# One decoder layer step: prompt attention as one pipeline over eight heads, the conv result parked in HBM, and two transposes of p in the decode

## The chip, the core and the metric

The kernel runs on one core of a Trainium2 chip. The metric is the device time of one execution in microseconds. TensorE (PE), VectorE (DVE), ScalarE (ACT), GpSimd (POOL) and SyncE (SP, which here only issues DMAs) each run their own queue in order and meet at semaphores.

## What is computed

The reference is one layer for a prompt of 1024 tokens and for 8 sequences that decode one token each over a paged past of 8192 tokens. All data are fp32. What matters here, cut from it:

```python
mod = (silu(c) @ w_ada + b_ada)                       # shifts, scales, gates
u = x * (1 + sc_a) + sh_a
h, gb, gc, cq, ckv, kr = split(u @ w_in)              # 3 x 512, 384, 256, 32
conv_out = gb * conv3(gc * h)                         # 512 channels
q = rms_norm(cq) @ w_uq                               # 8 heads x (64 + 32 rotary)
latent, k_rope = rms_norm(ckv), rope(kr)
k_nope, v = latent @ w_uk, latent @ w_uv              # prompt: 8 heads x 64
o = softmax(causal((q_nope @ k_nope + q_rope @ k_rope) * SM)) @ v
x = layer_norm(ALPHA * x + (1 + g_a) * (concat(conv_out, o) @ w_o))
x = layer_norm(ALPHA * x + (1 + g_f) * ffn(x * (1 + sc_f) + sh_f))
```

The decoded tokens attend in latent space: q_nope @ w_uk against the past latents, softmax, the weighted latents, then w_uv.

## The kernel before

Large products run in fp32r in three passes: each operand is split into a high part (an fp32r copy made by ACT) and a low part (the rest, made by DVE), and split_passes gives hi x hi, hi x lo, lo x hi. An all-engine barrier (end_stage) stands between stages. The stages in order: modulation and the samples' projection, decode (phase_decode, L408), modulation of x, the low-rank projection, conv (phase_conv), prompt attention (phase_prompt_attention, L1093), output projection with the first norm (phase_output_projection, L1624), FFN, second norm.

Decode works in 16 units (half of a sequence's past each) of four latent tiles. POOL fetches the tiles with indirect DMAs into 12 buffers (RAW); a buffer is free again when PE has weighed it (L484). DVE transposes them (L576), PE scores the unit (L472), the maximum over a head's tokens goes over PE and DVE to ACT, ACT takes exp into p_sb with every column four times over (L545), PE turns p_sb with eight transposes (L505), and ACT copies it to pT with four instructions (L555). PE's queue has the next unit's score between turning p and the weighing that needs pT.

Conv leaves its result in Mc (mix_conv, fp32r high and low part) in SBUF; phase_output_projection reads it as the first half of its eight k blocks, Ma (mix_attn) as the second. In conv a channel group k ends with the lower part of its last piece (L1088).

Prompt attention runs over four pairs of heads, the first written out and the other three in a loop. In a pair the weights are split, then all projections of the pair run: four q jobs of 9 matmuls x 512 columns (L1307), two k jobs of 6 (L1317), eight v tiles of 6 x 128 columns (L1329), each copied by ACT and its lower part made by DVE; the rotary part goes DVE, POOL (L1203), ACT, POOL. Then come 16 max units, one for each head and block of 128 queries: hi parts alone, up to 1024 columns in two of four PSUM banks, read by DVE's reduce_max (L1474) into a column of top. A row job (L1355) turns four of these columns into a row of 512 with four fp32 matmuls, and ACT writes it negated as the 97th row of QT (L1263); KT has ones there, so a score comes out less its running maximum. The main loop then takes 24 score blocks of 128 keys x up to 512 queries: score(n) on PE (L1368, with a mask matmul on the diagonal), exp(n) on ACT (L1250), hi(n-1) on ACT (L1257), lo(n-1) on DVE (L1479), weigh(n-4) on PE (L1381). Two PSUM banks hold scores. In the loop DVE takes a step's max unit before that step's lo. V has a 65th column of ones, so the 65th row of the weighed block is the denominator. A finished group of 512 queries is copied by ACT (L1270), its denominators are turned into four columns by PE (sums, L1392), inverted by DVE (L1484), spread over 64 partitions by PE (spread, L1400), multiplied by DVE (L1491), and split into Ma by ACT (L1275) and DVE (L1498). A pair's loop ends when its last group is done; PE's next projections wait for the next weights' split (L1447).

In the output projection, PE needs the high and low part of w_o's first column block (L1823) before its first matmul (L1732); SP loads w_o in eight pieces of 512 KB through two buffers.

## Time and profile before

| | us |
|---|---|
| median of 3 runs (1937.18 to 1940.99) | 1938.16 |
| the profiled execution, its own time | 1942.31 |
| its span, first to last instruction | 1940.3 |
| PE busy in the span | 1633.5 |
| DVE, ACT, POOL busy | 919.4, 487.0, 214.2 |
| mean granted TensorE clock, of full speed | 0.898 |
| attention stage, from the first instruction of it to its end | 597.7 to 961.4 |
| decode: first latent fetch to last weighing | 90.8 to 320.8 |

The sum of the prediction is made against the profiled execution (1942.31 us: the span of 1940.3 and 2.0 around it), which is 4.15 us above the median of the runs. The times in rows are us from the start of the span. A busy share is an average over stages with different limits, so the stage that changes is read by itself: the windows give each engine's busy time in a stretch with the granted clock, the waits and the timeline say what an engine stood for.

### The profile page before, as it was taken

What the parts mean: (1) busy time and instruction counts of PE and PEld (TensorE: products, weight loads), DVE (VectorE), ACT (ScalarE), POOL (GpSimd) and SP (SyncE); (2) the same over time, 40 slices, a digit from 0 to 9 for tenths busy, and PEclk for the clock granted to TensorE, in tenths of its full rate; (3) what the DMA queues carried; (4) which work ended last, traced back from release to release, by engine and by line L of the source; (5) the groups of instructions that cost most, each with busy time, mean ns of one, the idle gap of its engine ahead of it and who ended that gap; (6) DMA issues with size and microseconds to landing.
All of it is one profiled execution on the core that took longest, in us unless ns stands there. A gap on an engine that the chain in (4) does not pass through costs nothing. (4 is left out here: it accounts for less than half of the span.)

```text
span 1940.3 us, 28269 instructions
## 1 busy us (share of the span) xinstructions
PE 1633.5 (84%) x11240; PEld 1439.6 (74%) x11240; DVE 919.4 (47%) x1626; ACT 487.0 (25%) x960; POOL 214.2 (11%) x183
## 2 busy tenths in 40 slices
PE   4658886597996879788799469999999999999981
PEld 1234443497995667666598369999999999999981
DVE  1388884633326455445426834334424433442337
ACT  0012222322112435353423321111121111112123
POOL 0133432000002020202004400000000000000006
PEclk8879887598998788797999689999999999999995
DMA  9699994301211000000132131121121112112013
GB/s 379 268 367 379 367 362 136 111 19 50 55 33 33 1 15 1 14 0 0 43 98 83 60 105 59 33 65 32 32 65 38 59 32 65 32 32 65 1 66 132
DMA packets 112188, 183.70 MB, mean 95 GB/s; under 512 B 17606, under 2 KB 87118, under 8 KB 100844
## 3 DMA queue, kind: packets, MB, share of 16 engines
q1 hardware_dynamic: 97852, 101.98, 16.4%
q0 software_dynamic: 12480, 76.11, 10.1%
q10 hardware_dynamic: 1776, 4.51, 0.6%
q8 instruction: 55, 0.90, 0.2%
q14 instruction: 25, 0.20, 0.0%
HBM read 172.31 MB, written 10.21 MB: 94 GB/s over the span
## 5 line engine op out<-in xcount | busy, mean ns | idle before, releaser
L1947 PE MATMUL ps<-mix_conv,wf_hl 128*128 128x384 f32 (+1 forms) x1584 | 272.6, 321 | 11.4 <-DVE wf_hl L1972 11.4
L1947 PE MATMUL ps<-mix_attn,wf_hl 128*128 128x384 f32 (+1 forms) x1584 | 271.0, 320 | 0.0
L1947 PEld LDWEIGHTS ps<-mix_conv,wf_hl 128*128 128x128 f32 x1584 | 255.3, 189 | 11.5 <-DVE wf_hl L1972 11.5
L1947 PEld LDWEIGHTS ps<-mix_attn,wf_hl 128*128 128x128 f32 x1584 | 253.7, 188 | 0.0
L1961 PE MATMUL ps<-hid,wd_hl 128*128 128x384 f32 (+1 forms) x1584 | 249.9, 319 | 0.0
L1961 PEld LDWEIGHTS ps<-hid,wd_hl 128*128 128x128 f32 x1584 | 248.8, 188 | 0.0
L1987 DVE TENSOR_TENSOR h<-ps,gate 128x384 f32<-128x384 f32 (+1 forms) x66 | 34.0, 515 | 321.5 <-PE ps L1947 321.5
L2002 DVE TENSOR_TENSOR acc<-ps,acc 128x384 f32<-128x384 f32 (+1 forms) x240 | 123.7, 516 | 93.4 <-PE ps L1961 93.4
L576 DVE STREAM_TRANSPOSE lat_T<-lat_raw 128x2048 f32<-128x2048 f32 x64 | 146.7, 2295 | 36.3 <-DMA lat_raw<-in_cache_latent,idx_l 36.0
L1018 PE MATMUL ps<-U,wc_hl 128*128 128x384 f32 (+1 forms) x864 | 138.6, 324 | 8.7 <-DVE wc_hl L1032 8.7
L1018 PEld LDWEIGHTS ps<-U,wc_hl 128*128 128x128 f32 x864 | 138.4, 191 | 8.9 <-DVE wc_hl L1032 8.9
L1616 POOL TENSOR_TENSOR ln_y<-ln_y,ln_g 128x1024 f32<-128x1024 f32 (+3 forms) x18 | 38.1, 2118 | 966.0 <-ACT ln_y L1606 965.8
L1927 ACT ACTIVATE hid<-h 128x384 fp32r<-128x384 f32 (+1 forms) x66 | 32.4, 491 | 258.1 <-DVE h L1987 258.1
L1368 PE MATMUL ps<-QT,KT 97*128 97x512 f32 (+3 forms) x288 | 80.9, 396 | 5.9 <-ACT QT L1263 5.9
L472 PE MATMUL ps<-lat_T,q_block 128*32 128x256 f32 x1024 | 65.3, 412 | 23.2 <-DVE lat_T L576 23.2
L1474 DVE TENSOR_REDUCE top<-ps 128x1 f32<-128x128 f32 (+3 forms) x64 | 48.3, 756 | 67.2 <-PE ps L1344 65.8
L1381 PE MATMUL ps<-PT,V 128*65 128x512 f32 (+3 forms) x288 | 67.9, 352 | 14.5 <-ACT o_raw L1270 14.5
L458 POOL DMA_INDIRECT lat_raw<-in_cache_latent,idx_l x64 | 64.2, 1003 | 111.5 <-PE ps L484 102.0
L1479 DVE TENSOR_TENSOR PT<-prob,PT 128x512 fp32r<-128x512 f32 (+1 forms) x96 | 52.6, 555 | 50.3 <-ACT PT L1257 50.1
L1917 ACT ACTIVATE wd_hl<-wd_raw 128x1024 fp32r<-128x1024 f32 x22 | 23.1, 1052 | 197.0 <-PE ps L1961 197.0
L472 PEld LDWEIGHTS ps<-lat_T,q_block 128*32 128x32 f32 x1024 | 33.6, 119 | 51.0 <-issue 33.9
L1368 PEld LDWEIGHTS ps<-QT,KT 97*128 97x128 f32 x288 | 56.6, 222 | 19.6 <-issue 8.3
(313 smaller groups left out, 2268.1 us busy)
## 6 DMA issues: line engine op xcount, KB each, us to landing
w_ada_sb<-in_w_ada SPq DMA_DIRECT2D x24, 1024.0 KB, 12.3
wf_raw<-in_w_gate SPq DMA_DIRECT2D x22, 512.0 KB, 4.0
wf_raw<-in_w_up SPq DMA_DIRECT2D x22, 512.0 KB, 5.3
wd_raw<-in_w_down SPq DMA_DIRECT2D x22, 512.0 KB
wc_raw<-in_w_in SPq DMA_DIRECT2D x24, 256.0 KB, 3.2
x_nat<-in_x_prompt SPq DMA_DIRECT2D x4, 1024.0 KB, 8.3
wo_raw<-in_w_o SPq DMA_DIRECT2D x8, 512.0 KB, 4.0
ln_x<-in_x_prompt SPq DMA_DIRECT2D x8, 512.0 KB, 5.2
```

The source lines that it names most:

```text
L458: pool.indirect_dma_start(raw[:, r].rearrange("p i d -> p (i d)"), None, lat_rows_d, bass.IndirectOffsetOnAxis(ap=idx_l[:, n // 8, g:g + 1 ...
L472: last = pe.matmul(ps[32 * j:32 * j + 32, PSC[u % 2], 0:256].rearrange("p (i t) -> p i t", t=32), qblk[:, u // 2, c, :], x, start=c == 0, ...
L576: dve.transpose(latT[:, n % TSL].rearrange("p i c t -> p (i c t)"), raw[:, n % RAW].rearrange("p i d -> p (i d)")).then_inc(lat_turned, 1)
L1018: last = pe.matmul(ps[:, u % 6, 0:tn], w, x, start=j == 0, stop=j == 3 * KD - 1)
L1368: last = pe.matmul(ps[:, 4 + n % 2, q0:], k, q, start=j == 0, stop=j == 2 and not diagonal)
L1381: last = pe.matmul(ps[0:VD + 1, 6, q0:], v, p, start=kb == 0 and j == 0, stop=n in LAST and j == 2)
L1474: dve.reduce_max(top[:, u:u + 1], flat[:, 1024 * (u % 2):1024 * (u % 2) + (qb + 1) * P], AX_X).then_inc(top_out, 1)
L1479: dve.tensor_tensor(PT[:, n % NPT, 1, q0:], prob[:, n % NPR, q0:], PT[:, n % NPT, 0, q0:].bitcast(F32), ALU.subtract).then_inc(pt_lo, 1)
L1616: eng.tensor_tensor(y, y, self.g[0:rows, cols], ALU.mult).then_inc(scaled, 1)
L1947: last = pe.matmul(ps[:, 2 * (q % 2) + g, 0:tn], a, x, start=j == 0, stop=j == 3 * KD - 1)
L1961: last = pe.matmul(ps[:, 4 + q % 4, 0:tn], a, x, start=j == 0, stop=j == 5)
L2002: dve.tensor_tensor(at, ps[:, 4 + q % 4, 0:tn], at, ALU.add).then_inc(added, 1)
```

## The change

Decode: p_sb holds each column once (256 instead of 1024), so PE turns it with two transposes; ACT picks pT out of the result with 16 instructions of 64 columns instead of four of 256. The factor 0.25 on the sums falls away. The latent tiles get a thirteenth buffer.

Conv: Mc is written to HBM (mix_scratch) by POOL, one channel group after the other, and the stage ends when all four have landed. In the output projection POOL reads it back, PE takes the attention half of the k blocks first and waits for Mc in the very first column block only. The room of Mc holds KT during attention.

Attention: no loop over pairs but one run of 96 blocks (12 a head) with the same two score banks and the same lag of four. The projections, max units and row jobs of the next head are side jobs, listed in AT for each step S; they go through a ring of four PSUM banks (job i waits until job i-4 has been read). A unit of more than 512 keys is two jobs. Q, K and V have two sets of buffers. In a step PE does score(S), the side jobs, weigh(S-4); ACT exp(S), hi(S-1), the side jobs of S-1; DVE lo(S-1), then the side jobs of S-1, then a weight split, then out. A row job puts its four fp32 matmuls into four column groups (rows 0, 32, 64, 96 of a bank), and ACT writes the row with four instructions. V has a block of 64 columns of ones between the two heads' values, so a weighed block holds 64 rows of values and 64 equal rows of denominators; out() on DVE takes the reciprocal of 64 x 512 and multiplies. ACT writes the high part of Ma, POOL the low part. POOL also writes the ones and zeros of KT, V and QT before PE starts.

```diff
-RAW, TSL = 12, 7
+RAW, TSL = 13, 7
...
-        p_sb = sb("p_sb", [P, 2, 8, 4, 32])
+        p_sb = sb("p_sb", [P, 2, 256])
...
-                    for i in range(8):
-                        last = pe.transpose(ps[:, PT + i // 4, (i % 4) * P:(i % 4 + 1) * P],
-                                            p_sb[:, u % 2, i].rearrange("p r t -> p (r t)"), ident[:])
+                    for b in range(2):
+                        last = pe.transpose(ps[:, PT, b * P:(b + 1) * P], p_sb[:, u % 2, b * P:(b + 1) * P], ident[:])
...
-                        act.activation(p_sb[:, u % 2], ps[:, PSC[u % 2], 0:256].rearrange("p (i t) -> p i t", t=32).unsqueeze(2).to_broadcast([P, 8, 4, 32]), ACT.Exp, bias=negm[:, u % 2:u % 2 + 1],
+                        act.activation(p_sb[:, u % 2], ps[:, PSC[u % 2], 0:256], ACT.Exp, bias=negm[:, u % 2:u % 2 + 1],
...
-                        for r in range(4):
-                            part = slice(32 * r, 32 * r + 32)
-                            last = act.activation(pT[part, u % 2].rearrange("p i j h -> p (i j) h"),
-                                                  ps[part, PT:PT + 2, :].rearrange("p b (x r h) -> p (b x) r h", r=4, h=H)[:, :, r, :], ACT.Copy)
+                        for a in range(4):
+                            for r in range(4):
+                                src = ps[32 * a:32 * a + 32, PT, 0:256].rearrange("p (b j r h) -> p b j r h", b=2, r=4, h=H)
+                                last = act.activation(pT[32 * r:32 * r + 32, u % 2, a::4], src[:, :, :, r, :], ACT.Copy)
...
+            @block.gpsimd
+            def _(pool):
+                for k in range(KC):
+                    pool.wait_ge(o_lo, 3 * (k + 1))
+                    pool.dma_start(io["mix_scratch"][k], Mc[:, :, k, :]).then_inc(spilled, 16)
...
+    LAG, NPR, NPT = 4, 3, 4
+    NBH = 12
+    NB = H * NBH
...
+        V = sb("V", [P, 2, 2, NT, 3, VD], F32R)
...
+        AT = {}
+        for h in range(H - 1):
+            p, S = h // 2, h * NBH
+            n = h + 1
+            AT[S] = [("q", n, 0)]
+            AT[S + 1] = [("q", n, 1)]
+            if h % 2 == 0 and p + 1 < H // 2:
+                AT[S + 2], AT[S + 3] = [("k", p + 1, 0)], [("k", p + 1, 1)]
+            if h % 2 == 1:
+                AT[S + 2], AT[S + 3] = [("v", p + 1, 0)], [("v", p + 1, 1)]
+            AT[S + 4] = [("u", n, 0, 0), ("u", n, 1, 0), ("u", n, 2, 0)]
+            AT[S + 5] = [("u", n, 3, 0), ("u", n, 4, 0), ("u", n, 4, 1)]
+            AT[S + 6] = [("row", n, 0), ("u", n, 5, 0), ("u", n, 5, 1)]
+            AT[S + 7] = [("u", n, 6, 0), ("u", n, 6, 1)]
+            AT[S + 8] = [("u", n, 7, 0), ("u", n, 7, 1)]
+            AT[S + 10] = [("row", n, 1)]
+        FIRST = ([("q", 0, 0), ("k", 0, 0), ("q", 0, 1), ("k", 0, 1)] + [("u", 0, qb, 0) for qb in range(4)]
+                 + [("row", 0, 0)] + [("u", 0, qb, cc) for qb in range(4, NT) for cc in range(2)]
+                 + [("v", 0, 0), ("v", 0, 1), ("row", 0, 1)])
+        JOBS = FIRST + [j for S in range(NB) for j in AT.get(S, [])]
...
+                pool.wait_ge(mask_ok, 3)
+                for hl in range(2):
+                    pool.memset(KT[HD:HD + 1, :, hl].bitcast(F32), 1.0 - hl).then_inc(const_set, 1)
+                    pool.wait_ge(const_set, 2 * hl + 1)
+                    pool.memset(V[:, :, hl, :, 1, :].bitcast(F32), 1.0 - hl).then_inc(const_set, 1)
+                    pool.wait_ge(const_set, 2 * hl + 2)
+                pool.memset(QT[HD:HD + 1, :, 1].bitcast(F32), 0.0).then_inc(const_set, 1)
+                pool.wait_ge(const_set, 5)
...
+                def rotary(q):
+                    pool.wait_ge(r_out, i + 1)
+                    pool.tensor_tensor(r1[NOPE:HD, i % 2], r1[NOPE:HD, i % 2], r2[NOPE:HD, i % 2], ALU.add).then_inc(r_sum, 1)
...
+                        _, h, c = j
+                        for a in range(4):
+                            t0 = c * 512 + a * P
+                            last = act.activation(QT[HD:HD + 1, h % 2, 0, t0:t0 + P], src[32 * a:32 * a + 1, 0:P], ACT.Copy, scale=-1.0)
+                        last.then_inc(row_set, 1)
...
+                def exp(B):
+                    q0 = block_of(B)[3]
+                    act.wait_ge(scored, B + 1)
+                    wait(act, pt_lo, B - NPR + 1)
+                    act.activation(prob[:, B % NPR, q0:], ps[:, 4 + B % 2, q0:], ACT.Exp, scale=SM).then_inc(exp_out, 1)
+                def hi(B):
+                    q0 = block_of(B)[3]
+                    act.wait_ge(exp_out, B + 1)
+                    wait(act, weighed, B - NPT + 1)
+                    act.activation(PT[:, B % NPT, 0, q0:], prob[:, B % NPR, q0:], ACT.Copy).then_inc(pt_hi, 1)
...
+                for S in range(STEPS):
+                    if S < NB:
+                        exp(S)
+                    if 1 <= S <= NB:
+                        hi(S - 1)
+                    for j in AT.get(S - 1, []):
+                        aux(j)
+                    for j in AT.get(S - 3, []):
+                        if j[0] == "q":
+                            rotary_hi(*j[1:])
+                    if S in W_AT:
+                        split(*W_AT[S])
+                    B = S - LAG - 2
+                    if 0 <= B < NB and last_of_group(B):
...
+                def aux(j):
+                    kind, i = j[0], NO[j]
+                    bank = i % 4
+                    if i >= 4:
+                        before = JOBS[i - 4]
+                        if before[0] == "row":
+                            pe.wait_ge(row_set, group(*before[1:]) + 1)
+                        else:
+                            pe.wait_ge(aux_read, DVE_NO[before] + 1)
...
+                        pe.wait_ge(r_hi, group(h, qb // 4) + 1)
...
+                        if c == 0:
+                            pe.wait_ge(aux_read, DVE_NO[("u", h, 3, 0)] + 1)
+                        else:
+                            pe.wait_ge(top_max, h + 1)
+                        for a in range(4):
+                            last = pe.matmul(ps[32 * a:32 * a + 1, bank, 0:P], top[:, h % 2, 4 * c + a:4 * c + a + 1], ident[:],
...
+                def score(B):
+                    wait(pe, exp_out, B - 1)
...
+                def weigh(B):
+                    pe.wait_ge(pt_lo, B + 1)
...
+                pe.wait_ge(const_set, 5)
+                pe.wait_ge(mask_out, 2)
+                pe.wait_ge(kr_set, 4)
+                for j in FIRST:
+                    aux(j)
+                for S in range(STEPS):
+                    if S < NB:
+                        score(S)
+                    for j in AT.get(S, []):
+                        aux(j)
+                    if LAG <= S < NB + LAG:
+                        weigh(S - LAG)
...
+                def lo(B):
+                    q0 = block_of(B)[3]
+                    dve.wait_ge(pt_hi, B + 1)
+                    dve.tensor_tensor(PT[:, B % NPT, 1, q0:], prob[:, B % NPR, q0:], PT[:, B % NPT, 0, q0:].bitcast(F32),
+                                      ALU.subtract).then_inc(pt_lo, 1)
+
+                def out(B):
+                    h, c, _, _ = block_of(B)
+                    g, hh = group(h, c), h % 2
+                    part, den = slice(VD * hh, VD * hh + VD), slice(VD * (1 - hh), VD * (1 - hh) + VD)
+                    dve.wait_ge(weighed, B + 1)
+                    wait(dve, a_lo, g - 1)
+                    dve.reciprocal(o32[part, g % 2], ps[den, 6 + g % 2, :]).then_inc(inv_out, 1)
+                    dve.wait_ge(inv_out, g + 1)
+                    dve.tensor_tensor(o32[part, g % 2], ps[part, 6 + g % 2, :], o32[part, g % 2], ALU.mult).then_inc(o_scaled, 1)
...
+                for S in range(STEPS):
+                    if 1 <= S <= NB:
+                        lo(S - 1)
+                    for j in AT.get(S - 1, []):
+                        aux(j)
+                    if S in W_AT:
+                        split(*W_AT[S])
+                    B = S - LAG - 1
+                    if 0 <= B < NB and last_of_group(B):
+                        out(B)
...
-                        for k in range(KD):
+                        for k in (*range(KC, KD), *range(KC)):
+                            if n == 0 and k < KC:
+                                pe.wait_ge(mix_in, 16 * KC)
...
+                for k in range(KC):
+                    pool.dma_start(M["Mc"][:, :, k, :], io["mix_scratch"][k]).then_inc(mix_in, 16)
...
+             KT=nc.alloc_sbuf_tensor_at("KT", [HD + 1, 2, 2, 2, SEQ], F32R, offset=mix_at),
```

## Rows read from the trace of the kernel before

**Rows 1.** The page: engines' busy us, and granted clock in 40 slices.

```profile
PE 1633.5 (84%) x11240; PEld 1439.6 (74%) x11240; DVE 919.4 (47%) x1626; ACT 487.0 (25%) x960; POOL 214.2 (11%) x183
PEclk8879887598998788797999689999999999999995
```

**Rows 2.** Windows (busy us by engine, clock, DMA share, GB/s) of two stages.

```profile
597.70:961.40 363.70, 297.51 (x1568) 236.57 (x1568) 185.10 (x304) 153.61 (x309) 42.98 (x35) 0.83 0.04 8
597.70:635.90 38.20, 22.52 (x112) 18.31 (x112) 24.31 (x35) 10.39 (x19) 12.68 (x11) 0.74 0.20 42
635.90:696.90 61.00, 51.13 (x280) 40.31 (x280) 29.83 (x51) 30.42 (x63) 0.00 (x0) 0.86 0.00 1
110.00:290.00 180.00, 145.91 (x2014) 77.49 (x2006) 151.67 (x112) 46.22 (x121) 64.21 (x65) 0.88 0.93 365
```

**Rows 3.** Waits in attention: total us, times, longest.

```profile
PE ps L1307 <- DVE ukv_hl L1447: 28.4, 4, 14.2
```

**Rows 4.** Timeline (start, us, engine, line): groups of matmuls on TensorE.

```profile
707.38 2.96 PE L1317 MATMUL ps<-latT_hl,ukv_hl 128*128 128x512 f32 x12
710.18 5.47 PE L1329 MATMUL ps<-ukv_hl,latT_hl 128*128 128x128 f32 x48
...
655.17 1.03 PE L1355 MATMUL ps<-ident,top 128*1 128x128 f32 x8
...
311.06 1.05 PE L484 MATMUL ps<-lat_raw,p_T 128*8 128x256 f32 x16
```

**Rows 5.** Groups in attention by shape: count, busy us, mean ns, idle before.

```profile
L1479 DVE TENSOR_TENSOR PT<-prob,PT 128x512 fp32r<-128x512 f32 x48 | 33.1, 689 | 38.9 <-ACT PT L1257 38.8
...
L1203 POOL TENSOR_TENSOR rot<-rot 32x512 f32<-32x512 f32 x16 | 20.4, 1278 | 242.5 <-DVE rot L1458 242.5
...
L1474 DVE TENSOR_REDUCE top<-ps 128x1 f32<-128x512 f32 x8 | 5.5, 688 | 0.4
...
L1474 DVE TENSOR_REDUCE top<-ps 128x1 f32<-128x128 f32 x8 | 2.3, 291 | 16.4 <-PE ps L1344 16.4
...
L1191 POOL MEMSET mask<- 128x256 f32 x1 | 0.3, 305 | 259.9 <-POOLq L96 259.9
```

**Rows 6.** Timeline, first pair's loop: a block's score, exp, copy, lower part.

```profile
652.63 0.86 PE L1368 MATMUL ps<-QT,KT 97*128 97x512 f32 x3
...
653.53 0.60 ACT L1250 ACTIVATE prob<-ps 128x512 f32<-128x512 f32 x1 [0.18 <-PE ps L1368]
...
654.02 0.62 ACT L1257 ACTIVATE PT<-prob 128x512 fp32r<-128x512 f32 x1
...
654.68 0.69 DVE L1479 TENSOR_TENSOR PT<-prob,PT 128x512 fp32r<-128x512 f32 x1
```

**Rows 7.** Windows after a gap of TensorE (clock third from last).

```profile
628.00:630.00 2.00, 0.00 (x0) 0.00 (x0) 1.96 (x3) 0.92 (x2) 1.14 (x1) 0.91 0.00 0
...
636.00:646.00 10.00, 10.00 (x36) 8.16 (x36) 5.57 (x7) 4.25 (x8) 0.00 (x0) 0.50 0.00 0
```

**Rows 8.** Timeline of TensorE: the second pair's q matmuls after a gap.

```profile
696.95 10.60 PE L1307 MATMUL ps<-cqT_hl,uq_hl 128*128 128x512 f32 x36 [4.66 <-DVE ukv_hl L1447]
```

**Rows 9.** Groups by shape: narrow operations of VectorE that read PSUM.

```profile
L1484 DVE RECIPROCAL inv<-ps 128x4 f32<-128x4 f32 x16 | 2.8, 175 | 5.5 <-PE ps L1392 5.5
...
L1831 DVE TENSOR_TENSOR yT<-ps,modT 128x8 f32<-128x8 f32 x8 | 1.3, 158 | 0.1
```

**Rows 10.** A DMA issue (KB, us to landing); the output projection's first matmuls.

```profile
x_nat<-in_x_prompt SPq DMA_DIRECT2D x4, 1024.0 KB, 8.3
...
968.86 4.21 PE L1732 MATMUL ps<-mix_conv,wo_hl 128*128 128x384 f32 x12 [5.37 <-DVE wo_hl L1823]
```

**Rows 11.** Decode: groups by line and shape, and POOL's wait for a buffer.

```profile
L505 PE MATMUL ps<-ident,p_sb 128*128 128x128 f32 x128 | 24.1, 350 | 0.0
L555 ACT ACTIVATE p_T<-ps 32x256 f32<-32x256 f32 x64 | 24.0, 375 | 21.9 <-PE ps L505 21.4
...
POOL lat_raw L458 <- PE ps L484: 102.0, 33, 16.4
```

559 lines of the change are left out of this document (240 added, 319 removed).

## The prediction

> **What bounds the kernel now.** I read the page first: TensorE is busy 84% of the span, the granted clock is at its upper level in most slices and lower in a few [rows 1]. The windows by stage say where there is something to gain [rows 2]. The attention stage takes 363.7 us with PE busy 297.5 at a clock of 0.83, DVE 185.1, ACT 153.6: no engine is full. The reader is to see three things there. From the stage's start to the first score block pass 38.2 us. The next stretch, one pair's 24 blocks, lasts 61.0 us, PE busy 51.1 of them at a clock of 0.86. Between pairs PE drains and waits for the weights to be split: 28.4 us in four waits [rows 3]. Decode is another case: DMA is 93% busy there at 365 GB/s, so an engine that gets faster gives little.
>
> **Prices.** PE: twelve 512-column fp32r matmuls start 2.80 us before the next group, 0.233 us each, and 48 of 128 columns take 5.47, 0.114 each, so narrow ones cost a floor [rows 4]. A q job (9 x 512) is 2.1 us, a k job (6) 1.4, a v job (24 x 128) 2.7, a score or weigh of a full block 0.70, all twelve blocks of a head 6.6. The running max's row product takes 1.03 us for four fp32 matmuls in a row; the new one puts them in four column groups, as decode's weigh does, where eight matmuls of 256 columns take 1.05 in all [rows 4]: I take 0.4 (bounds 0.3 and 1.03). DVE: 0.69 for 512 columns, 0.29 for 128 [rows 5]. POOL's 32x512 sum is 1.28, its memset 0.3 for 256 columns [rows 5].
> The chain of one block [rows 6]: score starts at 652.63, exp at 653.53 (+0.90), its fp32r copy at 654.02 (+0.49), its lower part on DVE at 654.68 (+0.66), 0.69 long. In the new order ACT copies block s-1 after exp(s), and DVE reads the side jobs of step s-1 after lo(s-1). So lo(s-1) ends no earlier than 2.74 us after score(s) starts, and a side job of step s-1 is read behind it.
>
> **The reciprocal** is a new shape: 64x512 out of PSUM, 16 of them, where four columns took 0.175 [rows 9]. A product of 8 columns from PSUM takes 0.158, so about 0.150 before its first column; that leaves 0.025 for four, 6 ns each. The lower end is the 1.03 ns a column of the max reductions, (688 - 291)/384 [rows 5]. So r lies between 0.7 and 3.35 us; with the start taken as 0.158 it is 2.3. I take 2.7, between the two readings of the nearest row.
>
> **One head in the new pipeline, PE's queue walked.** Slots of a head that carries k jobs: score and weigh 13.3, 16 mask matmuls 1.8, max units 2.2, q 4.2, k 2.8, rows 0.8: 25.0 us (with v jobs 27.6, with neither 22.2). PE's queue can't pass a wait, and four stand in it:
> (a) step 5, unit (4,0): the ring of four banks wants unit (0,0) read, which on DVE is behind out() of the last group (r + 0.7), lo and that read: 1.4 + r.
> (b) step 6, row 0: wants unit 3 read, behind lo(5). From score(6)'s start: 2.74 + 0.69, PE is free at 0.70: 2.7.
> (c) step 7, unit (6,1): its bank is row 0's, free after ACT's exp(7), copy(6) and four row copies (four for one; 0.25 each, estimated on the line from 0.60 for 512 columns to 0.375 for 256 [rows 6, 11]): 2.95 against PE's 0.93: 2.0.
> (d) step 10, row 1: from score(8)'s start DVE does lo(7), two reads, out() (r + 0.8), lo(8), two reads and the max: 7.1 + r; PE has 3.9 of work: 3.2 + r.
> With 0.7 for a k job's bank, a head costs 35.0 + 2r, with v jobs 37.3 + 2r, with neither 31.9 + 2r; three, three and one of them: 248.6 + 14r = 286.4 us. Queued behind each wait is everything on PE: the next score and so ACT's next exp.
> First stretch: POOL now writes the constants, one partition x 4096 twice and 2048 once, V's ones twice; at 1 ns a column 12 us after the mask, so PE starts near 614.5 instead of 609.5. Then q, k, q, k (8 us cold), the rotation through DVE, POOL and ACT (another 4), twelve max units paced by DVE (7), v jobs and row 1 (8): 42.5 us where 38.2 were. Head 7 has no side jobs: 14.2 of PE, part of two out() (2), then lag, r + 0.7, ACT 0.65, POOL 1.3 and the sample's columns: 27 with them.
> **Clock.** It fell in a PE gap of 2.4 us (0.91 in 628 to 630) and stayed at 0.50, 1.2 GHz, from 636 to 646 [rows 7]; after a gap of 4.66 us 36 full matmuls took 10.60 us, against 8.4 by their full price [rows 8]. (d) is 5.9 us with r = 2.7, then dense work: 2 us a head, 14 in all. Bounds: nothing, and 7 a head if (a) drops it already and the sparse steps don't lift it, as from 636 to 646.
> Stage: 42.5 + 286.4 + 27 + 14 = 370, against 363.7: **+6**. The pairs' loops, drains and the sums and spread products on PE go, and four ordered waits in each head take their place.
>
> **The rest.** Conv's spill: three of four pieces lie under the matmuls; the fourth starts when the last lower part is written and the stage waits for it. 1 MB from HBM lands 8.3 us after its issue [rows 10]; bounds 4 and 10, I take 7. Its reload is 4.2 MB beside w_o's first 1 MB; at 365 GB/s 14.5 us from the start of the stage. PE began at 968.9 [rows 10] and now has 3 to 4 us of the attention half, then waits to about 978: +6, between 2 and 12. POOL has only these DMAs and much later the norms.
> Decode: two transposes for eight take 24.1 us x 3/4 over 16 units = 1.1 us a unit off PE, exp reads a quarter of its columns, and ACT's copies go from 4 of 256 columns to 16 of 64: 1.5 to about 3.3 us, the narrow one estimated at 0.21 on the same line as above [rows 11], behind which only the next weigh waits, and it stands in PE's queue behind the next score's 72 matmuls: hidden. The thirteenth buffer acts on the 102 us that POOL waited for PE [rows 11]. But DMA is 93% busy: if 2% of 180 us goes, -4; bounds -12 and +2.
> Sum: +6 + 7 + 6 - 4 = +15 on the profiled 1942.3; the median of the runs is 4 lower, 1938.2, so **1953**.
>
> **A rule against the change.** A column costs 6 ns in the row, by my reading. The Trainium skill ("VectorE: DVE Perf Modes", walkthrough of the 8-slice pipeline) says that a reciprocal runs as an iterative divide with a repeat count of eight. If that means eight passes a column, the row's 6 ns nearly agrees. It is rival 2, and its price from rows is below.
>
> **Rivals.**
> 1. *The waits melt.* Place: (b), (c) and the fixed part of (d). If DVE and ACT get to the side jobs before lo(s-1) and exp(s) hold them, PE's queue flows, the clock stays up, and a head costs 8 us less. 7 x 8 + 14 = 70: 1883. It decides from 2.2 us a head on, 15/7. For it: the old loop, with one unit to a step, kept PE busy 51.1 of 61.0 us through the same chain of 2.74 us [rows 2, 6]. Against: there DVE read the unit before lo, and two units had two pairs of banks; here it reads after lo and up to three jobs a step share four banks.
> 2. *The reciprocal takes eight columns' time*, 8 x 1.03 ns: r = 4.4. 14 x 1.7 = +24: 1977; with more clock lost 1985.
> 3. *It runs a column per 1.03 ns*: r = 0.7, 14 x 2.0 = 28 less: 1925.
> 4. *The clock stays low through the sparse steps*: 5 more a head, 35 with head 7: 1988.
> That the change does not do what it says, the spill not hidden at all: 3 x 7 us more, inside the range.
>
> **How the numbers follow.** Forecast 0.36 (1940 to 1972), rival 1 0.28 (1865 to 1900), rival 2 0.14, rival 3 0.12, rival 4 0.10. Range for 8 in 10: 1875 to 2000; the likeliest case's own is 1940 to 1972. Within 0.2% (4 us, about what a measurement of this kernel can tell from none) lie 0.05, from the lower edge of the forecast and the upper one of rival 3. Faster: 0.28 + 0.10 + 0.02 = 0.40. Slower 0.55.
>
> **What would show it.** Right: in the changed trace PE's idle time before the row product and before the units is 9 to 12 us a head beside 2r, released by DVE's reductions and ACT's QT rows; heads are 40 to 43 us apart; the reciprocal takes 2.3 to 3.4 us; PE waits at the output projection for Mc. Wrong: heads 32 us apart or less (rival 1), a reciprocal of 0.7 or 4.4, a granted clock under 0.7 over the stage (rival 4), DMA at 98% in decode with more than 8 us gone. The sum is wrong first if the order of DVE's queue matters less than I make it.

## The result, and the profile after

The changed kernel takes **2010.2 us** (median of 4 runs, 2008.95 to 2013.02) where the kernel before, run beside it, takes 1938.8 (4 runs, 1937.2 to 1941.0). The ratio is 1.037, with a 95% interval of 1.0352 to 1.0388: slower by 71 us, where 15 were forecast and the range ended at 2000. The profiled execution has a span of 2008.6, 68.3 more than before's 1940.3. By stage, from the last operation of one to the first of the next, these are:

| stretch | before | after | difference | forecast |
|---|---|---|---|---|
| up to the conv's last lower part (decode in it) | 596.7 | 581.5 | -15.2 | -4 |
| from there to the attention's first operation | 1.0 | 6.0 | +5 | +7 |
| attention | 363.7 | 427.4 | +64 | +6 |
| output projection and all behind it | 979.0 | 993.7 | +14.7 | +6 |

The page has the same two rows as [rows 1]: engines' busy us, and the granted clock in 40 slices. In slices 12 to 20 it lies mostly between 0.6 and 0.8.

```profile
PE 1627.9 (81%) x10888; PEld 1441.8 (72%) x10888; DVE 972.1 (48%) x1645; ACT 508.6 (25%) x1184; POOL 251.7 (13%) x212
PEclk8889995889987777777669959999999999999996
```

Windows of after, columns as in [rows 2]: decode, the attention stage, its first stretch, one head, and three short windows of the next head.

```profile
110.00:290.00 180.00, 151.81 (x2101) 81.70 (x2097) 160.80 (x120) 71.32 (x315) 65.16 (x65) 0.96 0.94 382
587.60:1015.00 427.40, 293.90 (x1312) 238.06 (x1312) 238.87 (x324) 153.07 (x341) 74.84 (x56) 0.72 0.03 7
587.60:633.30 45.70, 25.29 (x115) 21.58 (x115) 29.33 (x34) 8.90 (x18) 18.70 (x12) 0.61 0.17 38
633.30:683.20 49.90, 36.13 (x138) 28.16 (x135) 25.96 (x39) 20.97 (x46) 6.50 (x5) 0.67 0.06 11
686.00:701.00 15.00, 15.00 (x103) 13.71 (x101) 7.75 (x12) 6.31 (x14) 3.80 (x3) 1.00 0.00 1
707.00:722.00 15.00, 10.47 (x39) 7.76 (x38) 3.71 (x7) 4.14 (x10) 0.35 (x1) 0.50 0.00 0
731.00:735.00 4.00, 4.00 (x18) 3.01 (x11) 0.64 (x2) 1.10 (x4) 0.00 (x0) 0.50 0.00 0
```

The reader is to see two things. The stage has 256 matmuls fewer than before's 1568, and still PE is busy 293.9 us in it against 297.5, because the clock is 0.72 and not 0.83. And inside one head the clock has exactly its two levels: 2.4 GHz in the dense steps (686 to 701), 1.2 GHz behind the first gap (707 to 722), and again at 731, behind the last one. Between the two it was up for some 7 us (1.00 from 723.5 to 729.5).

The waits of TensorE in the attention (total us, times, longest), to be set beside [rows 3], are the four that the walk named, (d), (a), (b) and (c) in this order:

```profile
PE ps L1402 <- DVE top L1471: 36.1, 7, 5.6
PE ps L1391 <- DVE top L1468: 29.8, 7, 5.7
PE ps L1402 <- DVE top L1468: 18.8, 7, 2.8
PE ps L1391 <- ACT QT L1292: 13.3, 7, 1.9
```

How one gap comes about, in head 1 (timeline: start, us, engine, line): the division holds VectorE for 4 us, then come the lower part of a block and the tops, and only then may TensorE write its next unit.

```profile
701.26 3.36 DVE L1509 RECIPROCAL o<-ps 64x512 f32<-64x512 f32 x1
704.66 0.68 DVE L1511 TENSOR_TENSOR o<-ps,o 64x512 f32<-64x512 f32 x1
705.27 0.67 DVE L1500 TENSOR_TENSOR PT<-prob,PT 128x512 fp32r<-128x512 f32 x1
...
701.62 0.22 PE L1394 MATMUL ps<-mask_r,ident_r 128*128 128x128 f32 x1
706.20 0.80 PE L1391 MATMUL ps<-KT,QT 96*128 96x512 f32 x2 [4.35 <-DVE top L1468]
...
708.08 1.48 PE L1416 MATMUL ps<-QT,KT 97*128 97x512 f32 x3
712.18 0.60 PE L1402 MATMUL ps<-ident,top 128*1 128x128 f32 x8 [2.62 <-DVE top L1468]
...
730.89 0.61 PE L1402 MATMUL ps<-ident,top 128*1 128x128 f32 x8 [5.59 <-DVE top L1471]
```

The score of a full block takes 1.48 us at 708.08, where [rows 6] had 0.86: the low clock, on each operation behind the gap.

The first stretch has the low clock too, behind waits of 2 us at 615 to 618, and keeps it with no gap in the work: TensorE works without a pause from 618.6 on, the clock is at 0.50 (13.0 of 13.0 us busy in 620 to 633) and is back only at 638. The two v jobs take 10.44 us; in head 1, at the full clock, one takes 2.85.

```profile
622.39 10.44 PE L1383 MATMUL ps<-uv_hl,latT_hl 128*128 128x128 f32 x48
...
691.65 2.85 PE L1383 MATMUL ps<-uv_hl,latT_hl 128*128 128x128 f32 x24
```

The output projection of after, to be set beside [rows 10]: the first accumulation is held up in its middle.

```profile
1022.13 4.21 PE L1754 MATMUL ps<-mix_attn,wo_hl 128*128 128x384 f32 x12 [5.02 <-DVE wo_hl L1847]
1035.96 4.21 PE L1754 MATMUL ps<-mix_conv,wo_hl 128*128 128x384 f32 x12 [9.62 <-DMA mix_conv<-mix_scratch]
```

### The profile page after: what moved, and what is told of

It is laid out like the page before. It is cut to its first block and busy times, and to the rows that moved or that the text cites. A ratio compares the mean times of both kernels' runs of the same rounds, so it can differ in the third digit from the quotient of the medians.

```text
span 2008.6 us, 27438 instructions
## 1 busy us (share of the span) xinstructions
PE 1627.9 (81%) x10888; PEld 1441.8 (72%) x10888; DVE 972.1 (48%) x1645; ACT 508.6 (25%) x1184; POOL 251.7 (13%) x212
## 5 line engine op out<-in xcount | busy, mean ns | idle before, releaser
L1500 DVE TENSOR_TENSOR PT<-prob,PT 128x512 fp32r<-128x512 f32 (+1 forms) x96 | 59.1, 618 | 164.0 <-ACT PT L1310 163.3
L472 PE MATMUL ps<-lat_T,q_block 128*32 128x256 f32 x1024 | 79.6, 411 | 31.2 <-DVE lat_T L573 23.8
L1951 ACT ACTIVATE hid<-h 128x384 fp32r<-128x384 f32 (+1 forms) x66 | 32.4, 491 | 258.2 <-DVE h L2011 258.2
L1431 PE MATMUL ps<-PT,V 128*128 128x512 f32 (+3 forms) x288 | 96.7, 458 | 0.9 <-DVE PT L1500 0.8
L1416 PE MATMUL ps<-QT,KT 97*128 97x512 f32 (+3 forms) x288 | 91.1, 435 | 2.5 <-ACT prob L1304 2.5
L1304 ACT ACTIVATE prob<-ps 128x512 f32<-128x512 f32 (+1 forms) x96 | 46.9, 489 | 180.9 <-PE ps L1418 108.3
L472 PEld LDWEIGHTS ps<-lat_T,q_block 128*32 128x32 f32 x1024 | 43.0, 117 | 63.2 <-issue 55.1
L1391 PE MATMUL ps<-KT,QT 96*128 96x512 f32 (+2 forms) x96 | 46.0, 544 | 50.3 <-DVE top L1468 29.8
L1416 PEld LDWEIGHTS ps<-QT,KT 97*128 97x128 f32 x288 | 66.0, 250 | 13.4 <-ACT prob L1304 2.6
```

The costliest lines, as they stand in the source:

```text
L472: last = pe.matmul(ps[32 * j:32 * j + 32, PSC[u % 2], 0:256].rearrange("p (i t) -> p i t", t=32), qblk[:, u // 2, c, :], x, start=c == 0, ...
L1304: act.activation(prob[:, B % NPR, q0:], ps[:, 4 + B % 2, q0:], ACT.Exp, scale=SM).then_inc(exp_out, 1)
L1391: last = pe.matmul(ps[:, bank, 0:n], QT[0:HD, h % 2, 0, qb * P:(qb + 1) * P], KT[0:HD, h // 2 % 2, 0, h % 2, cc * 512:cc * 512 + n], start ...
L1416: last = pe.matmul(ps[:, 4 + B % 2, q0:], k, q, start=n == 0, stop=n == 2 and not diagonal)
L1431: last = pe.matmul(ps[:, 6 + g % 2, q0:], v, p, start=kb == 0 and n == 0, stop=last_of_group(B) and n == 2)
L1500: dve.tensor_tensor(PT[:, B % NPT, 1, q0:], prob[:, B % NPR, q0:], PT[:, B % NPT, 0, q0:].bitcast(F32), ALU.subtract).then_inc(pt_lo, 1)
```

## The experiments

The theory after the result (A): the four waits of a head cost what the walk says, and on top of it each gap takes the clock down for the steps behind it. The rivals: the length of the reciprocal alone (B); the amount of TensorE's work, not its gaps (B'); the order of the side jobs with the reciprocal covered (C); VectorE's whole work as the bound (D). Each run has its own profile; the stage's length and clock in it are from one window over the attention, and the last column sums TensorE's four longest waits in the heads. Decode ended up to 6 us apart between profiles with the same decode, so the attention is compared by its stage and not by the span. The times are medians of 2 to 10 runs.

| kernel | time, us | ratio to before | stage | clock | PE busy | waits |
|---|---|---|---|---|---|---|
| changed kernel | 2010.2 | 1.037 | 427.4 | 0.72 | 293.9 | 98.0 |
| a_copy | 1949.7 | 1.0049 | 368.3 | 0.76 | 276.8 | 61.2 |
| a_pieces | 1966.7 | 1.0142 | 386.1 | 0.73 | 286.3 | 61.5 |
| a_fill | 2041.9 | 1.0529 | 461.3 | 0.74 | 341.9 | 87.3 |
| a_gapfill | 1972.8 | 1.0181 | 394.9 | 0.83 | 301.8 | 56.5 |
| a_plan | 1947.1 | 1.0029 | 366.2 | 0.77 | 281.8 | 51.2 |
| a_plan_p | 1909.9 | 0.9843 | 330.5 | 0.83 | 265.4 | 32.3 |
| a_best | 1896.5 | 0.9769 | 327.7 | 0.84 | 264.2 | 34.0 |

### The length of the reciprocal

```diff
-                    dve.reciprocal(o32[part, g % 2], ps[den, 6 + g % 2, :]).then_inc(inv_out, 1)
+                    dve.tensor_copy(o32[part, g % 2], ps[den, 6 + g % 2, :]).then_inc(inv_out, 1)
```

> The changed kernel with the sixteen reciprocals (64 partitions x 512, 3.355 us each) replaced by a plain copy of the same tile out of PSUM; the division by the sum is left out, every other instruction and wait stays. A copy of 512 columns takes about 0.65 us in this kernel's rows, so each of the sixteen places loses 2.7 us. Theory A (the sparse steps run at the low clock because the gaps behind the reciprocal are long, and the reciprocal itself costs its length on top): 16 x 2.7 = 43 us from the length and another 15 to 35 from a clock that stays up; the attention stage goes from 427.5 to 350-370, its granted clock from 0.72 to over 0.80, the kernel to 1930-1955. Theory B (the length alone, the clock follows other things): the stage goes to 384-390 with the clock still at 0.72 +- 0.02, the kernel to 1965-1972. Theory C (the order of the side jobs on VectorE and ScalarE costs the time, the reciprocal is covered): under 15 us, the kernel over 1995.

Measured 1949.7 us, ratio 1.0049 (1.0026 to 1.0072); the stage shrinks by 59.1. Its stage window:

```profile
587.70:956.00 368.30, 276.79 (x1312) 224.91 (x1312) 196.40 (x324) 153.08 (x341) 75.32 (x56) 0.76 0.04 8
```

Its copies, in the groups by shape (count, busy us, mean ns), and then the two waits that moved:

```profile
L1509 DVE COPY o<-ps 64x512 f32<-64x512 f32 x16 | 11.0, 689 | 1.4 <-PE ps L1431 1.0
```

```profile
PE ps L1402 <- DVE top L1471: 15.2, 7, 3.1
PE ps L1391 <- DVE top L1468: 13.8, 7, 3.0
```

The copies take 42.7 us less than the reciprocals (16 x 2.67), the waits shrink by 36.8, and PE is busy 17.1 us less with the same instructions. So the length explains 37 to 43 and the clock the rest, at the lower end of the 15 to 35 that A gave it; its own level of over 0.80 was missed (0.76). That the gaps left at (b), (c) and in part at (a) and (d) are the reason is not shown. C falls. B's 384 to 390 falls too, though the clock moved little.

### The same division in pieces

The reciprocal is cut into four of 128 columns, one to a step, with the product behind the last; ScalarE's and GpSimd's halves come three steps later.

```diff
-                    dve.reciprocal(o32[part, g % 2], ps[den, 6 + g % 2, :]).then_inc(inv_out, 1)
-                    dve.wait_ge(inv_out, g + 1)
+                    cols = slice(j * P, (j + 1) * P)
+                    dve.reciprocal(o32[part, g % 2, cols], ps[den, 6 + g % 2, cols]).then_inc(inv_out, 1)
+                    if j < 3:
+                        return
+                    dve.wait_ge(inv_out, 4 * g + 4)
...
-                    B = S - LAG - 1
-                    if 0 <= B < NB and last_of_group(B):
-                        out(B)
+                    for j in range(4):
+                        B = S - LAG - 1 - j
+                        if 0 <= B < NB and last_of_group(B):
+                            out(B, j)
```

> The changed kernel with each reciprocal cut into four of 128 columns, one a step over four steps (steps 8 to 11 for a head's first half, 4 to 7 of the next head for its second), the product and the two halves of the result three steps later. VectorE's sum is the same or up to 0.3 us a head more. If what hurts is that the lo part and the tops queue behind one operation of 3.4 us (theories A and B), the waits of TensorE on the tops and the lo part, 100 us in the stage, shrink by 1.5 to 2.5 us at each of the sixteen places: 25 to 40 us, the kernel at 1970-1985, with A also a clock over 0.76. If VectorE's whole work in these steps is what bounds (theory D), the gain is under 8 us: 2002-2012.

Measured 1966.7 us, ratio 1.0142 (1.0099 to 1.0184), the stage 41.3 us shorter, a little more than the 25 to 40 expected (and the time 3 us under its range), although VectorE does more: the pieces cost 952 ns each, 60.7 in all against 53.7. What hurt is one long operation in front of short ones that others wait for. D falls for this plan of jobs. The clock, 0.73, stayed under the 0.76 of A: the waits shrank by as much as with the copy (61.5 left against 61.2), but PE's busy time by 7.6 us only, where the copy had 17.1.

### More matmuls beside the gaps, and in them

First, three duplicates of a score's first pass ahead of each score of the sparse steps:

```diff
                     wait(pe, exp_out, B - 1)
                     diagonal = kb >= 4 * c
+                    for _ in range(3 if B % NBH >= 4 else 0):
+                        pe.matmul(ps[:, 4 + B % 2, q0:], KT[:, h // 2 % 2, 0, h % 2, kb * P:(kb + 1) * P],
+                                  QT[:, h % 2, 0, c * 512 + q0:(c + 1) * 512], start=True, stop=True)
```

> The changed kernel with three more matmuls ahead of each score of blocks 4 to 11 of a head (duplicates of its first pass into the same bank, overwritten by the score itself; the result is the same). They are 9984 columns a head, 4.2 us of TensorE at the full clock and 8.3 at half, 33 to 67 us in the stage. Theory A (the clock is low because TensorE does too little in the sparse steps, and at the full clock those steps would be shorter): the granted clock of the attention stage rises from 0.72 to 0.80 or more, and the stage lasts 405 to 430 although 33 us of work were added. Theory B': the clock doesn't answer to such work, it stays at 0.70-0.74, and the stage grows by what of the added work isn't hidden in TensorE's waits: 445 to 480.

Measured 2041.9 us, ratio 1.0529 (1.0498 to 1.0561): the stage got 33.9 us longer and its clock moved to 0.74. That is what B' expected of both, and A's numbers were missed: the gaps were still there, 87.3 us of them. The clock did answer a little. The added matmuls took 66.2 us of TensorE, so its other work took 275.7 for 293.9, 18 us less. I put the theory anew: it is mainly the gaps. So the next kernel puts the matmuls into two of the four gaps, ahead of the waits (b) and (d), in the bank that the row of tops overwrites:

```diff
                         _, h, c = j
+                        for _ in range((6, 16)[c] if h else 0):
+                            pe.matmul(ps[:, bank, :], KT[:, (h - 1) // 2 % 2, 0, (h - 1) % 2, 0:P],
+                                      QT[:, (h - 1) % 2, 0, 0:512], start=True, stop=True)
                         if c == 0:
                             pe.wait_ge(aux_read, DVE_NO[("u", h, 3, 0)] + 1)
```

> The changed kernel with matmuls of 512 columns ahead of TensorE's waits at the two rows of tops: six before row 0 and sixteen before row 1 of each of seven heads, written into the row's own bank and overwritten by it (the result is the same). At the full clock the sixteen take some 3.5 us, at half the six some 2.6: both fit into the gaps of 5.2 and 2.7 us that stand there, so TensorE waits less but nothing is released earlier or, if they fit, later. Theory A (a gap takes the clock down for the steps behind it): with 55 us of the 98 us of gaps filled, the clock of the stage rises from 0.72 to 0.76 or more and the stage gets shorter, 427.4 to 392-415, the kernel 1975-1998, although 154 matmuls were added. Theory B'' (the clock doesn't depend on these gaps): stage 427 to 435 with the clock at 0.72, the kernel 2010-2018.

Measured **1972.8 us**, ratio 1.0181 (1.0145 to 1.0218): 37 us less than the changed kernel, with 154 matmuls more. The stage is 32.5 us shorter, within the 392 to 415 expected; the median is 2 us under its range. The windows (the stage, and five stretches of head 1):

```profile
581.80:976.70 394.90, 301.80 (x1466) 246.12 (x1466) 238.85 (x324) 153.12 (x341) 75.33 (x56) 0.83 0.04 8
677.00:690.00 13.00, 13.00 (x94) 12.25 (x93) 7.50 (x12) 6.07 (x14) 3.80 (x3) 1.00 0.00 1
695.00:700.00 5.00, 4.56 (x13) 3.94 (x14) 1.18 (x4) 1.31 (x3) 1.26 (x1) 0.50 0.00 0
702.00:704.00 2.00, 1.82 (x10) 1.26 (x9) 0.17 (x1) 0.39 (x1) 0.00 (x0) 1.00 0.00 0
708.50:710.00 1.50, 1.50 (x6) 1.21 (x5) 1.25 (x3) 0.53 (x2) 0.00 (x0) 0.50 0.00 0
717.00:725.00 8.00, 7.75 (x44) 6.38 (x45) 1.39 (x5) 3.53 (x11) 0.00 (x0) 1.00 0.00 0
```

Its timeline at the two rows of head 1, and the waits that are left there in all heads:

```profile
698.70 2.42 PE L1398 MATMUL ps<-QT,KT 97*128 97x512 f32 x6
701.43 0.40 PE L1405 MATMUL ps<-ident,top 128*1 128x128 f32 x8 [0.31 <-DVE top L1471]
...
712.03 3.96 PE L1398 MATMUL ps<-QT,KT 97*128 97x512 f32 x16
717.25 0.40 PE L1405 MATMUL ps<-ident,top 128*1 128x128 f32 x8 [1.26 <-DVE top L1474]
```

```profile
PE ps L1405 <- DVE top L1474: 8.3, 7, 2.5
...
PE ps L1405 <- DVE top L1471: 3.7, 5, 1.1
```

The clock is down after gap (a), as in the changed kernel, but up again at about 700.5, in the first fill; it falls once more behind the gap (c) that was left (708.5 to 710) and stays up behind row 1. It is low for some 10 us of this head between (a) and (d), where the changed kernel has 17, and for none behind (d), where that has 7. The two gaps went from 54.9 to 12.0 us and the fill took 43.6, so the time up to those rows is the same within a microsecond. What the stage lost is what PE's other work takes: 301.8 - 43.6 = 258.2 us busy instead of 293.9, for the same instructions, **36 us less**. Busy time times mean clock, a rough measure of the work, is 214 us here (258.2 x 0.83) and 212 in the changed kernel (293.9 x 0.72), so this is the clock.

How much a gap costs behind itself does not follow from its length, though. Against the changed kernel, PE's work outside the fills shrank by 36 us here for 42 us of waits less, by 17 for 37 with the copy, by 8 for 37 with the pieces, and by 18 for 11 with the matmuls beside the gaps. The new plan below has 51 us of waits left and a clock of 0.77; this run has 56.5 left and 0.83. So where the gaps lie, and the work put in, count as well. These runs don't tell the two apart.

### Another plan of the side jobs

```diff
-            AT[S + 4] = [("u", n, 0, 0), ("u", n, 1, 0), ("u", n, 2, 0)]
-            AT[S + 5] = [("u", n, 3, 0), ("u", n, 4, 0), ("u", n, 4, 1)]
-            AT[S + 6] = [("row", n, 0), ("u", n, 5, 0), ("u", n, 5, 1)]
-            AT[S + 7] = [("u", n, 6, 0), ("u", n, 6, 1)]
-            AT[S + 8] = [("u", n, 7, 0), ("u", n, 7, 1)]
-            AT[S + 10] = [("row", n, 1)]
+            AT[S + 4] = [("u", n, 0, 0), ("u", n, 1, 0)]
+            AT[S + 5] = [("u", n, 2, 0), ("u", n, 3, 0)]
+            for j in range(4):
+                AT[S + 6 + j] = [("u", n, 4 + j, 0), ("u", n, 4 + j, 1)]
+            AT[S + 10] = [("row", n, 0)]
+        for n in range(1, H):
+            AT.setdefault(n * NBH + 1, []).append(("row", n, 1))
```

> The changed kernel with another plan of the side jobs and nothing else: the tops of the next head two a step in steps 4 to 9 (now three, three, two, two, two in 4 to 8), row 0 alone in step 10 (now ahead of two units in step 6), row 1 in step 1 of its own head (now step 10 of the head before). TensorE's waits in the sparse steps are 29.8 (tops' banks), 18.8 (row 0), 13.3 (bank of row 0) and 36.1 (row 1), 98 us in sum. Theory A (each job follows its reader on VectorE or ScalarE by less than a step, and each gap also lowers the clock for what comes after; the run with more matmuls showed that the clock answers to the gaps and not to the amount of work): rows 0 and 1 and the bank of row 0 no longer wait (68 us), the waits behind the reciprocal stay in part (10 to 25 us); the granted clock of the stage rises from 0.72 to 0.80 or more; stage 427.4 to 335-365, the kernel 1918-1948. Theory D (VectorE's queue is the bound, 29.9 us of work a head and more beside the reciprocal): the waits come back at other jobs; stage 385-410, kernel 1968-1993, VectorE busy over 0.9 of the sparse steps.

> As the new plan, with the reciprocals in four pieces too. By theory A the last waits behind the reciprocal go as well: 10 to 25 us less than the plan alone, stage 320-345, clock over 0.85, the kernel 1903-1928. By theory D (VectorE bound) the pieces bring nothing once the plan is changed: within 5 us of the plan alone.

Measured: the plan alone 1947.1 us, ratio 1.0029 (1.0011 to 1.0047), stage 366.2, a microsecond outside A's 335 to 365 and far from D's 385 to 410; with the pieces **1909.9**, ratio 0.9843 (0.9824 to 0.9863), stage 330.5. Stage window and longest wait of the plan alone:

```profile
585.50:951.70 366.20, 281.84 (x1312) 227.91 (x1312) 236.91 (x324) 153.39 (x341) 75.35 (x56) 0.77 0.04 9
```

```profile
PE ps L1403 <- DVE top L1469: 24.5, 7, 4.1
```

The same of the plan with pieces, with two of its longest waits:

```profile
587.80:918.30 330.50, 265.43 (x1312) 213.38 (x1312) 245.29 (x372) 153.94 (x341) 75.22 (x56) 0.83 0.05 9
```

```profile
PE ps L1392 <- DVE top L1469: 10.5, 16, 1.5
...
PE ps L1432 <- DVE o L1515: 8.2, 7, 3.0
```

With the plan alone 51.2 us of waits are left, where A had 10 to 25: the longest, at a row of tops (L1403) that A had said would not wait, stands behind the whole reciprocal and is up to 4.1 us long. With the pieces none over 3.0 is left in the heads, and the two edits together take 96.9 us off a stage that had grown by 63.7: the pipeline itself is 33 us faster than the loops over pairs [rows 2], once its queue doesn't stop. The clock missed its expected marks again (0.77 for 0.80, 0.83 for 0.85), in part by the first stretch, which runs at 0.61: from the first score on the second kernel's is 0.87.

### The first stretch

TensorE's first four jobs no longer wait for the casts of the rotated key rows, and GpSimd's memsets start behind those casts; TensorE waits for the constants only before the first score.

```diff
-                pe.wait_ge(const_set, 5)
+                for j in FIRST[0:4]:
+                    aux(j)
                 pe.wait_ge(mask_out, 2)
                 pe.wait_ge(kr_set, 4)
-                for j in FIRST:
+                for j in FIRST[4:]:
                     aux(j)
+                pe.wait_ge(const_set, 5)
...
                 pool.wait_ge(mask_ok, 3)
+                pool.wait_ge(kr_set, 4)
                 for hl in range(2):
```

> The changed kernel with its first stretch reordered: TensorE's first four side jobs (q and k of head 0) no longer wait for the casts of the rotated key rows, and GpSimd's five memsets start only behind those casts. If the casts took 9.4 us because the memsets ran beside them (against 4 x 1.33 for the same work in the kernel before), they now take 5 to 6 us, and VectorE's reads that now lie beside the memsets get longer instead; if the casts are slow for another reason (their shape, the source), they stay at 9 us. TensorE starts near 594 instead of 604. The first score comes 5 to 9 us earlier, the kernel at 2001-2005. Rival: the memsets merely collide with the later reads, and the first score moves by under 3 us.

Measured 2005.7 us, ratio 1.0343 (1.0312 to 1.0374). The casts in the timeline of the changed kernel, then in this one's, with a read of PSUM and GpSimd's memset that lies beside it:

```profile
594.32 9.41 DVE L1517 CAST KT<-mix_attn 32x2048 fp32r<-32x2048 f32 x4
```

```profile
594.37 4.62 DVE L1520 CAST KT<-mix_attn 32x2048 fp32r<-32x2048 f32 x4
...
599.48 0.69 DVE L1483 TENSOR_TENSOR rot<-ps,trig 32x512 f32<-32x512 f32 x1
```

```profile
599.12 3.52 POOL L1229 MEMSET KT<- 1x4096 f32 x1 [10.50 <-DVE KT L1520]
```

The four casts take half the time when no memset runs beside them, and the reads of PSUM don't get longer. The rows of the changed kernel show more: a cast does not run slower beside a memset, it stands still until the memset ends.

```profile
588.59 3.68 DVE L1451 CAST mask_r<-mask 128x256 fp32r<-128x256 f32 x1 [0.66 <-POOL mask L1224]
588.61 3.51 POOL L1228 MEMSET KT<- 1x4096 f32 x1
...
596.78 1.92 POOL L1230 MEMSET V<- 128x1024 f32 x1
```

```profile
L1439 DVE CAST mask_r<-mask 128x256 fp32r<-128x256 f32 x1 | 0.3, 286 | 0.0
```

The small cast takes 3.68 us and ends 0.15 behind the memset of 3.51, where it took 0.29 in the kernel before; and a memset of V that starts inside a cast takes 1.92 us instead of 0.98 (592.17). The Trainium skill ("GPSIMD Engine Reference", "1. Specifications") lists SBUF interfaces shared with VectorE, with contention for its two-port modes and for two SBUF inputs. The rows agree so far as they go: the casts, SBUF to SBUF, take 0.56 ns a column by themselves and not 1.03, and they wait; the operations that read PSUM do not. TensorE starts at 594.06 and not at 603.99, but the first score comes 2.4 us earlier only: the rotation's sum on GpSimd now stands behind the memsets (610.17). So the rival's part held, under 3 us, though the casts did get short; the stage is 3.3 us shorter, and the median, 4.5 us less, lies just above the expected 2001 to 2005.

### The decode alone, and with twelve slots

The kernel before with the change's decode; then the same with

```diff
-RAW, TSL = 13, 7
+RAW, TSL = 12, 7
```

> The kernel before with the decode's change alone: thirteen slots for the gathered latents, the probabilities turned in two transposes of 128 x 128 and copied out in sixteen small copies a unit. In the changed kernel everything up to the conv's end came 15.2 us earlier, where 4 had been forecast. If that gain is the decode's own it stands here too: 1921-1926. If half of it came from somewhere else (the spill's or the attention's new layout of SBUF, another placing of tiles), 1930-1936.

> As the decode's change alone, but with twelve slots as before. If the gain comes from the thirteenth slot (more gathers in flight, the DMA share from 0.93 to 1.00), nearly nothing is left: 1934-1938. If it comes from the shorter turning (VectorE and TensorE free the slots earlier, and the gathers never stop), nearly all: 1922-1927. In between, both.

Measured: decode alone **1925.7 us**, ratio 0.993 (0.9907 to 0.9953), 13.1 us less; with twelve slots 1935.0, ratio 0.9989 (0.9973 to 1.0005), which can't be told from no change. The window of [rows 2] in the first and the second, and GpSimd's wait for a slot in the second (102.0 before):

```profile
110.00:290.00 180.00, 150.25 (x2186) 82.61 (x2181) 161.81 (x123) 71.11 (x315) 65.21 (x65) 0.97 0.94 384
```

```profile
110.00:290.00 180.00, 142.60 (x2030) 76.05 (x2022) 156.63 (x117) 66.42 (x294) 65.30 (x65) 0.90 0.97 383
```

```profile
POOL lat_raw L458 <- PE ps L484: 91.9, 30, 14.6
```

With thirteen slots VectorE has made its last turn of a gathered tile by 283.4, with twelve by 294.9, before by 303.2. By the medians the shorter turning is worth 3.8 us of the 13.1, not safely told from nothing, and the slot, added to it, the rest. What the slot does with the old turning wasn't run. The DMA share rose in more even steps: 0.93 to 0.97 with the turning and to 1.00 with the slot. (The DMA share of 0.94 has ten idle microseconds at the window's end in it; over 110 to 280 it is 1.00.)

### The parking alone

The kernel before with the change's writes to HBM and reads back, and nothing else.

> The kernel before with the parking alone: the conv's result goes to HBM as it is made and is read back at the output projection, whose first accumulation takes the attention half first. SBUF isn't used for anything else meanwhile. From the changed kernel's trace: 5 us between the conv and the attention and 14.7 at the output projection, where 7 and 6 had been forecast. If those are the parking's own: 1955-1961. If the projection's part was caused by something else (the attention's last writes, the weights asked for at the same time by another order), 1946-1952.

Measured 1956.7 us, ratio 1.009 (1.0055 to 1.0125): 17.9 us more. The output projection:

```profile
973.66 4.21 PE L1743 MATMUL ps<-mix_attn,wo_hl 128*128 128x384 f32 x12 [5.74 <-DVE wo_hl L1836]
986.68 4.21 PE L1743 MATMUL ps<-mix_conv,wo_hl 128*128 128x384 f32 x12 [8.82 <-DMA mix_conv<-mix_scratch]
```

The parking costs by itself, 17.9, about what it costs in the changed kernel (5.0 and 14.7). The changed kernel's 71.4 less these 17.9, plus the decode's 13.1, leave 66.6 for the attention; its stage shows 63.7.

### An earlier reload, and all together

```diff
-                pool.wait_ge(spilled, 16 * KC)
...
+                    for n in {6 * NBH + 2: range(0, 3), NB: range(3, 8)}.get(S, ()):
+                        pool.wait_ge(scored, min(S, NB))
+                        pool.dma_start(M["Mc"][:, n // KC, n % KC, :], io["mix_scratch"][n % KC][:, n // KC]).then_inc(M["mix_in"], 16)
...
-                for k in range(KC):
-                    pool.dma_start(M["Mc"][:, :, k, :], io["mix_scratch"][k]).then_inc(mix_in, 16)
```

> The changed kernel with the parked result fetched earlier, and the spill's end waited for later: three of its eight planes are read back as soon as head 5's last score has left their place, the other five behind head 7's last score (some 9 us before the attention's end), in place of all of them behind the attention; the spill's landing is waited for by the writers of the keys, not by the conv's end. If the 14.7 us at the output projection are the reload's traffic ahead of the first accumulation and beside the pieces of w_o, 9 to 13 of them go, and 2 to 5 of the 5 us behind the conv: 1993-1999. If the output projection's start is held by something else (the first pieces of w_o, which the kernel before waits for too), under 5 in sum: over 2005.

> All of it on the changed kernel: new plan, reciprocals in pieces, first stretch reordered, earlier reload. By theory A the gains add up: 85 to 105 (plan and pieces), 4.5 (first stretch, as measured), 11 to 18 (reload) from 2010: 1885-1910, under the kernel before (1938.8) and under the kernel before with the decode's change alone (1925.7). If VectorE is the bound in the attention, 1935-1965.

Measured: the reload alone 1997.2 us, ratio 1.0293 (1.0271 to 1.0316). From the attention's end on it takes 983.2 us, 10.4 less than the changed kernel, as expected. But between the conv and the attention 5.6 us are left of 6.0, where 2 to 5 were to go: that stretch isn't the program's wait for the spill. GpSimd starts its next work 4.6 us after its last DMA's issue with no wait in between, and what holds it isn't settled; that part of the expectation was wrong.

All together: **1896.5 us**, ratio 0.9769 (0.9753 to 0.9786), in the middle of what was expected, 44 us faster than the kernel before and 29 faster than its decode alone.

## Why the prediction was right or wrong

**The direction** was right, the size wrong, by 57 us. Where they are, on the prediction's own terms:

- **The four waits: right in place and cause, less so in size.** Seven heads wait 98.0 us in them: (a) 4.26, (b) 2.69, (c) 1.90, (d) 5.16 each, released by the instructions that the walk named. With the measured reciprocal the walk gives 4.76, 2.7, 2.0 and 6.56, or 112 us: 14 too many, 10 of them in (d). On record, with 2.7 for the reciprocal, the walk has 103, and that it comes so close to the 98 is luck: a reciprocal put too short and a wait (d) put too long. Rival 1 is out, the waits did not melt. The walk's sum has a slip of 1.4 us: its own terms give 36.9 and 31.5 for the heads with v jobs and with neither, where 37.3 and 31.9 stand.
- **The reciprocal: between the bounds, at their upper end.** 3.355 us where 2.7 was taken from the two readings of [rows 9]; 14 times 0.65 is 9 us. The reading that takes 0.150 us before the first column and 6 ns for each was the true one: 512 columns take 3355 ns and 128 take 952, so 6.26 ns a column and 0.15 us of start. Rivals 2 and 3 are out. Against VectorE's 1.03 ns a column [rows 5] this is 6.1 column times. The sentence of the Trainium skill ("VectorE: DVE Perf Modes", walkthrough of the 8-slice pipeline) on a repeat count of eight doesn't give the price: eight column times would be 8.2 ns, and the measurement decides.
- **The clock: the step that failed.** It was charged 2 us a head, bounded by 0 and 7. The seven heads last 350.9 us, from 633.3 to about 984.2. Less the waits of 98.0, PE works 252.9 us in them, 36.1 a head. The walk's slots without waits are 248.6 less 65.1, or 26.2 a head. The difference, **9.9 a head, 69 in all, stood at 14**, and it lies beyond the bound of 7 a head too. Some 5 us of it are short waits of other kinds (3.9 for the k jobs' banks, of which the walk has 2.1); the rest is PE's own work, 35.4 us a head, which at the heads' mean clock of 0.73 would be 25.8 at the full one. The filled gaps show that it is the clock: PE's other work, the same instructions, shrank by 36 us. The prediction let the clock fall at (d), where dense work lifts it again, and named the other case, (a) drops it and the sparse steps don't lift it, only as a bound and as rival 4, with 5 more a head and a chance of 0.10. That rival was the mechanism, and it too was priced low. In head 1 the clock is down for 17 us behind (a) and for 7 more behind (d). Rival 4's sign, under 0.7 over the stage, would have missed it: the stage has 0.72. The rows in hand already had the larger price. [rows 8] cost 2 us, and that was taken; but in [rows 7] PE is busy for all of ten microseconds at 0.50, which is 5 us lost, and the low clock lasts to 650 (the row below).
- **First stretch:** 45.7 for 42.5. PE starts 16.4 us into the stage, as put (16.8), but what it waited for were VectorE's casts beside the memsets, not the memsets. The mean clock of the stretch is 0.61, and from 618.6 on it is 0.50 with PE busy throughout: the v jobs and the row, put at 8 us, take 11.
- **Head 7 and the drain:** 30.8 for 27.
- **Decode:** -15.2 in the profile and -13.1 alone, for -4 with a bound of -12. The premise was that a queue at 93% has 2% to give. It gave all seven: the DMA share went to 1.00 at 404 GB/s over 110 to 280. So here the whole idle share could be had, and not 2% of it.
- **Spill:** +5 for +7, inside its bounds, but by luck: the landing it was priced by isn't what takes the time, as the run that doesn't wait for it shows (5.6 of 6.0 left).
- **Reload:** +14.7 for +6, bounds 2 to 12. PE waits until 21.0 us after the attention's end, not 16.6. The sum had the first 1 MB of w_o beside the 4.2 MB; but the third piece is asked for too, and pieces that come late hold later matmuls (its upper part is made at 1036.59, 21.6 us behind the attention's end, where before had its own at 11.4).

The row of the kernel before in which the larger price stands, the low clock behind the stage's first wait:

```profile
635.90:650.00 14.10, 13.42 (x45) 10.73 (x46) 6.15 (x9) 5.73 (x11) 0.00 (x0) 0.50 0.00 1
```

What TensorE had done when the clock rose differs in the changed kernel: it had worked without a pause for about 4 us at 723, for 6 at 737 and for 19 in the first stretch. Why is open.

The four changes of the attention's terms, 9 for the reciprocal, 55 for the clock, 3 and 4 for the ends, less 14 for the walk's waits, make 57, the stage's 427.4 less 370. Decode, spill and reload together come within 5 us of their forecast, which is luck: decode was 11 us better than forecast, the reload 9 worse, and each lies outside its bounds. Of the signs of being right, the reciprocal's length, the releasers and the wait for Mc came true; heads 40 to 43 us apart did not (50), nor 9 to 12 us of waits a head beside the two reciprocals (7). Of the signs of being wrong, decode's came true: over 8 us gone, with a DMA share of 1.00 over 110 to 280.
